# Blocks of 1 to 8 visible tiles: one version of the first half per core

**Profiler page.** How to read it: one execution, slowest core, us unless ns; L and a number is a source line. 1 busy time by engine, 2 the same in 40 slices (tenths; PEclk the granted TensorE clock), 3 DMA queues, 4 the chain that set the end, 5 groups by cost and what they waited for, 6 DMA issues and landing times.

```text
span 701.4 us, 6340 instructions; the slowest of 8 cores (687.7 to 701.4 us)
## 1 busy us (share of the span) xinstructions
PE 557.6 (79%) x2060; PEld 349.8 (50%) x2060; DVE 378.9 (54%) x788; ACT 263.4 (38%) x618; POOL 193.8 (28%) x166
## 2 busy tenths in 40 slices
PE   7999999999989999758578488398497486576665
PEld 6887788988756897524134135144153132222211
DVE  3856944386545423873654754744843834734343
ACT  5836226400554551243333343333423423432324
POOL 4203003411320130423323242252153153243320
PEclk9899899899999998979979989989799799899999
DMA  8914403500350659599999999999999999999994
GB/s 224 299 41 127 113 0 84 157 1 0 81 160 7 234 148 339 163 321 334 337 339 341 332 335 340 329 346 334 324 338 339 339 334 342 333 334 333 337 342 175
DMA packets 32145, 170.70 MB, mean 243 GB/s; under 512 B 3952, under 2 KB 4464, under 8 KB 15088
## 3 DMA queue, kind: packets, MB, share of 16 engines
q0 software_dynamic: 18576, 134.23, 56.7%
q1 hardware_dynamic: 13536, 36.07, 17.3%
HBM read 169.76 MB, written 0.52 MB: 243 GB/s over the span
## 4 chain that ended last, share of the span: by engine, by line
PE 44%; DMA 37%; DVE 12%; issue 3%; ACT 3%; POOL 1%; SPq 0%; DVEq 0%; ACTq 0%; POOLq 0%
DMA UV<-uv,IDX 35%; PE PS L587 11%; PE PS L331 11%; PE PS L329 9%; PE PS L382 4%; DVE WL L839 2%; DVE JUNK L1095 1%; PE PS L490 1%; PE PS L450 1%; PE PS L522 1%; PE PS L438 1%; DMA XRAW<-x_t 1%; DMA WRAW<-w_in 1%; ACT DIAG L776 1%; DVE PROD L872 1%
## 5 line engine op out<-in xcount | busy, mean ns | idle before, releaser
L587 PE MATMUL PS<-UV,DIAG 128*128 128x512 f32 x512 | 254.7, 641 | 121.5 <-ACT DIAG L776 121.3
L1095 DVE SCALAR_TENSOR_TENSOR JUNK<-UV,N 128x1024 f32<-128x1024 f32 x128 | 155.2, 1224 | 181.9 <-DMA UV<-uv,IDX 180.4
L587 PEld LDWEIGHTS PS<-UV,DIAG 128*128 128x128 f32 x512 | 97.7, 202 | 275.9 <-ACT DIAG L776 182.6
L1155 POOL DMA_INDIRECT UV<-uv,IDX x127 | 134.2, 1057 | 285.0 <-PE PS L587 241.4
L770 ACT ACTIVATE GELU<-DOT 128x1 f32<-128x1 f32 x128 | 25.7, 201 | 196.3 <-DVE JUNK L1095 196.3
L1120 POOL TENSOR_TENSOR WL<-WRAW,WH 128x512 fp32r<-128x512 f32 x26 | 38.1, 1473 | 126.9 <-ACT WH L608 126.6
L331 PE MATMUL PS<-WH,XH 128*128 128x512 f32 x152 | 61.8, 407 | 5.9 <-DVE WL L839 3.4
L331 PE MATMUL PS<-WL,XH 128*128 128x512 f32 x152 | 60.4, 397 | 0.0
L331 PE MATMUL PS<-WH,XL 128*128 128x512 f32 x152 | 60.2, 396 | 0.0
L776 ACT ACTIVATE DIAG<-consts,COEF 128x128 f32<-128x128 f32 x128 | 51.4, 401 | 4.2
L839 DVE TENSOR_TENSOR WL<-WRAW,WH 128x512 fp32r<-128x512 f32 x30 | 33.8, 1172 | 32.0 <-ACT WH L608 31.9
(11 more groups left out here) (211 smaller groups left out, 595.5 us busy)
## 6 DMA issues: line engine op xcount, KB each, us to landing
WRAW<-w_in SPq DMA_DIRECT2D x56, 256.0 KB, 5.6
WQ<-w_q SPq DMA_DIRECT2D x4, 2048.0 KB, 19.9
XRAW<-x_t SPq DMA_DIRECT2D x16, 256.0 KB, 10.0
WO<-w_out SPq DMA_DIRECT2D x2, 2048.0 KB, 12.6
UV<-uv,IDX POOLq DMA_INDIRECT x127, 19.6
SUB<-sub_t SPq DMA_DIRECT2D x2, 512.0 KB, 11.0
masks<-level_masks SPq DMA_DIRECT2D x1, 512.0 KB, 6.1
kmask<-key_mask SPq DMA_DIRECT2D x1, 512.0 KB, 9.3
```

The source lines that it names most:

```text
L587: mm = pe.matmul(bank(2 + i), DIAG[n % 4][:, :], UV[n % RING][:, D + i * 512:D + (i + 1) * 512], start=False, stop=n == SLOTS - 1)
L1095: dve.scalar_tensor_tensor(out=JUNK[n % 2][:, :], in0=UV[n % RING][:, 0:D], scalar=1.0, in1=N2[:, :], op0=ALU.mult, op1=ALU.mult, accum_ou ...
L1155: pool.indirect_dma_start(UV[n % RING][:, :], None, uv, bass.IndirectOffsetOnAxis(ap=IDX[:, n:n + 1], axis=0)).then_inc(uv_in[n % RING], 16)
```

**Old kernel.**

| what | value |
|---|---|
| median of 3 runs | 705.05 us |
| the profiled execution: its time, its span on the slowest core (core 6) | 703.37 us, 701.4 us |
| spans of cores 0 to 7 | 687.7, 695.4, 698.8, 696.0, 698.6, 692.9, 701.4, 696.6 us |
| mean granted clock of cores 0 to 7 | 0.945, 0.944, 0.939, 0.941, 0.931, 0.930, 0.926, 0.924 |
| busy on core 6: TensorE, VectorE, ScalarE, GpSimd | 79%, 54%, 38%, 28% |
| chain that ended last, by engine | PE 44%, DMA 37%, VectorE 12% |
| gather queue (q0) | 18,576 packets, 134.23 MB |

**Computes.**

```python
n1 = rmsnorm(x, norm_mix_w)                       # x: (1024 tokens, 1024)
proj = n1 @ w_in                                  # 7 sections of 512 columns: Q F I G of HGRN2, Q K V of attention
# HGRN2: S_t = diag(f_t) S_(t-1) + (1 - f_t) outer i_t ; o_t = S_t^T q_t    (causal, 4 heads)
# attention: softmax(q1 k1) - lam * softmax(q2 k2), key chunk <= query chunk (chunks of 64, 4 heads)
h = x + concat(hgrn2, attention) @ w_out
n2 = rmsnorm(h)
# PEER, 8 heads: scores of n2 @ w_query against 2 x 128 sub-keys, top 16 of 16,384 experts
ue, ve = u[idx], v[idx]                           # 128 experts for each token, 8 KB for one expert's u and v
y = h + sum(g * gelu(ue . n2) * ve)
out = rmsnorm_final(y)
```

**Change tried.** Core c now computes block `BLOCK_OF[c]`: blocks 7, 0, 6, 1, 5, 2, 4, 3 on cores 0 to 7, and works on only the block number plus one tiles that hold tokens. For SyncE, TensorE, ScalarE and VectorE the first half is written out eight times, and each engine branches on the core's number to its version. With one to four tiles F and DK have one token part, of 128 to 512 columns, with more a second one of 128 to 512. The state from earlier tiles is left out for one tile. GpSimd's first half, the weights and the second half stay as they were.

```diff
+BLOCK_OF = (7, 0, 6, 1, 5, 2, 4, 3)
+class Plan:
+    def __init__(self, tiles):
+        self.tiles, self.tokens = tiles, tiles * P
+        self.widths = [512, self.tokens - 512] if tiles > 4 else [self.tokens]
+        halves = len(self.widths)
+        self.groups = [(s, g) for s in ORDER
+                       for g in range(HEADS * halves if s in (F_, DK_) else tiles if s in (I_, DV_) else 1)]
...
+        def by_place(eng, name, body):
+            place = nc.partition_id([eng.engine])
+            def choose(lo, hi):
+                if hi - lo == 1:
+                    body(Plan(BLOCK_OF[lo] + 1))
+                    return
+                mid = (lo + hi) // 2
+                with eng.If(place < mid):
+                    choose(lo, mid)
+                with eng.Else():
+                    choose(mid, hi)
+                eng.sem_inc(placed[name], 1)
+            choose(0, CORES)
...
-            for k in range(KD):
-                sp.dma_start(XRAW[:, k, half(1)], x_t[:, k, half(1)]).then_inc(x2_in[k], 16)
+            def stage1(p):
+                if p.tiles > 4:
+                    for k in range(KD):
+                        sp.dma_start(XRAW[:, k, half(1)], x_t[:, k, half(1)]).then_inc(x2_in[k], 16)
...
+            by_place(sp, "sp", stage1)
...
-                        mm = pe.matmul(bank(group_bank(n)), w[:, k, h * P:(h + 1) * P], x[:, ts, k, :], start=first, stop=last)
+                            mm = pe.matmul(bank(p.bank(n))[:, 0:p.widths[ts]], w[:, k, h * P:(h + 1) * P],
+                                           x[:, ts, k, 0:p.widths[ts]], start=first, stop=last)
...
-            for g in range(1, 6):
+                for g in range(1, min(6, p.tiles)):
                     project(I_, g)
...
-            for g in range(4):
-                project(DV_, g)
-                att_scores(g)
+                for g in range(4):
+                    if g < p.tiles:
+                        project(DV_, g)
+                    att_scores(g)
...
+            by_place(pe, "pe", stage1)
...
-    for c in range(CORES):
-        own, before = x[c * P:(c + 1) * P], c * P
+    for b in BLOCK_OF:
+        own, before = x[b * P:(b + 1) * P], b * P
         laid = np.concatenate([own, x[:before][::-1], np.zeros((T - P - before, D), np.float32)])
```

More of the change, by code:

```diff
@@ L48, with feature_tile, columns, bank @@
 ORDER = (F_, Q_, I_, DQ_, DK_, G_, DV_)
-GROUPS = [(s, g) for s in ORDER for g in (range(8) if s in (F_, I_, DK_, DV_) else range(1))]
-GROUP = {sg: n for n, sg in enumerate(GROUPS)}
 FIRST = 4
-F_BANKS = (0, 1, 2, 3, 4, 5, 0, 1)
+BLOCK_OF = (7, 0, 6, 1, 5, 2, 4, 3)
 DVE_CHUNKS = (1, 2, 4, 5, 7)
-def feature_tile(s, g):
-    return (g % HEADS, g // HEADS) if s == F_ else (g // 2, g % 2)
 def half(i):
     return slice(512 * i, 512 * (i + 1))
[L68 to L79, removed]
+class Plan:
[5 more added lines that the diff above has]
+                       for g in range(HEADS * halves if s in (F_, DK_) else tiles if s in (I_, DV_) else 1)]
+        self.group = {sg: n for n, sg in enumerate(self.groups)}
+        self.f_groups = HEADS * halves
+    def feature_tile(self, s, g):
+        if len(self.widths) == 1:
+            return g, 0
+        return (g % HEADS, g // HEADS) if s == F_ else (g // 2, g % 2)
+    def columns(self, i):
+        return slice(512 * i, 512 * i + self.widths[i])
+    def bank(self, n):
+        if self.tiles > 4:
+            return (0, 1, 2, 3, 4, 5, 0, 1)[n] if n < 8 else (n - 6) % 3
+        return n if n < 5 else (n - 5) % 3
+    def evacuator(self, n):
+        return "dve" if self.groups[n][0] in (F_, DK_) else "act"
+    def evacuated(self, n):
+        return self.evacuator(n), sum(self.evacuator(m) == self.evacuator(n) for m in range(n + 1))
+    def w_free(self, c):
+        before, k = c // KD - 1, c % KD
+        return k == KD - 1, (sum(s in ORDER[:before + 1] for s, _ in self.groups) if k == KD - 1
+                             else before * (KD - 1) + k + 1)
 def spread(ap, axis, n):
@@ L301, in _ @@
[L301 to L310, removed]
+            def stage1(p):
+                if p.tiles > 4:
+                    for k in range(KD):
+                        sp.dma_start(XRAW[:, k, half(1)], x_t[:, k, half(1)]).then_inc(x2_in[k], 16)
+                for dst, src in ((consts[:, :], cst), (lb_in[:, :, :], lb), (lam_in[:, :, :], lam), (hg_gain[:, :], hg_norm),
+                                 (da_gain[:, :], da_norm), (ffn_col[:, :], norm_ffn_t)):
+                    sp.dma_start(dst, src).then_inc(consts_in, 16)
+                for dst, src in ((masks[:, :, :], level_masks), (kmask[:, :], key_mask)):
+                    sp.dma_start(dst, src).then_inc(masks_in, 16)
+                for c in range(KD, 7 * KD):
+                    wait_all(sp, low_parts(c - KD))
+                    load_w(c)
+                sp.wait_ge(hg_mask, HEADS)
+                for dst, src in ((XN, x_n), (ffn_w, norm_ffn)):
+                    sp.dma_start(dst[:, :], src).then_inc(x_own_in, 16)
+                sp.dma_start(SUB[1][:, :, :], sub_t[:, 1, :, :]).then_inc(sub_in[1], 16)
+                who, count = p.evacuated(p.group[DK_, p.f_groups - 1])
+                sp.wait_ge(out_of[who], count)
+                sp.dma_start(SUB[0][:, :, :], sub_t[:, 0, :, :]).then_inc(sub_in[0], 16)
+                sp.wait_ge(proj_done, p.group[DV_, min(3, p.tiles - 1)] + 1)
+                for i in range(2):
+                    sp.dma_start(WO[i][:, :, :], w_out[:, i, :, :]).then_inc(wo_in[i], 16)
+                sp.wait_ge(proj_done, len(p.groups))
+                for i in (0, 1, 2, 3):
+                    if i == 1:
+                        sp.wait_ge(at_tr, HEADS)
+                    sp.dma_start(WQ[i][:, :, :], w_q[:, i, :, :]).then_inc(wq_in[i], 16)
+                sp.wait_ge(at_o, 1)
+                sp.dma_start(fin_w[:, :], norm_fin).then_inc(fin_in, 16)
@@ L335, in wait_bank @@
[L335 to L357, removed]
@@ L359, in turn_own @@
-            def turn_own(n, b):
-                pe.wait_ge(q_raw, n + 1)
-                for h in range(HEADS):
[L363 to L415, removed]
-                for h in range(HEADS):
-                    mm = pe.transpose(tiles(4 + b % 4)[:, h, :], F[:, h, (b + 1) * P:(b + 2) * P], ident)
-                mm.then_inc(kt_tr, 1)
@@ L494, in att_turn @@
-            def att_turn(h):
-                pe.wait_ge(at_comb, h + 1)
-                if h == 0:
-                    pe.wait_ge(at_max, 2 * HEADS)
-                elif h >= 2:
-                    pe.wait_ge(at_t, h - 1)
-                for j in range(TT):
-                    mm = pe.transpose(tiles(4 + 2 * (h % 2), 2)[:, j, :], P0[h][:, j * P:(j + 1) * P], ident)
-                mm.then_inc(at_tr, 1)
-            for g in range(4):
-                project(DV_, g)
-                att_scores(g)
@@ L524, in _, with stage1, passes, product @@
-            mm.then_inc(at_o, 1)
+            def stage1(p):
+                def passes():
+                    return (WH, XH), (WH, XL), (WL, XH)
+                def product(n, k):
+                    s, g = p.groups[n]
+                    for j, (w, x) in enumerate(passes()):
+                        first, last = k == 0 and j == 0, k == KD - 1 and j == 2
+                        if s in (F_, DK_):
+                            h, ts = p.feature_tile(s, g)
+                            mm = pe.matmul(bank(p.bank(n))[:, 0:p.widths[ts]], w[:, k, h * P:(h + 1) * P], x[:, ts, k, 0:p.widths[ts]],
+                                           start=first, stop=last)
+                        else:
+                            mm = pe.matmul(bank(p.bank(n)), x[:, g // 4, k, g % 4 * P:(g % 4 + 1) * P], w[:, k, :], start=first,
+                                           stop=last)
+                    return mm
+                def wait_bank(n):
+                    for m in range(n - 1, -1, -1):
+                        if p.bank(m) == p.bank(n):
+                            who, count = p.evacuated(m)
+                            pe.wait_ge(out_of[who], count)
+                            return
+                def project(s, g, between=None):
+                    n, sec = p.group[s, g], ORDER.index(s) * KD
+                    wait_bank(n)
+                    last_group = n + 1 == len(p.groups) or p.groups[n + 1][0] != s
+                    for k in range(KD):
+                        if g == 0:
+                            wait_all(pe, low_parts(sec + k))
+                        mm = product(n, k)
+                        if k == KD - 1:
+                            mm.then_inc(proj_done, 1)
+                        elif last_group:
+                            mm.then_inc(w_used, 1)
+                        if k == 3 and between:
+                            between()
+                def turn_own(n, b):
+                    pe.wait_ge(q_raw, n + 1)
+                    for h in range(HEADS):
```

(291 more changed lines are left out.)

541 lines of the change are left out of this document (201 added, 340 removed).

**Forecast.** TensorE was taken to bound the kernel up to about 290 us, then the expert gather. From 705 us, 15 us gained in the gather less 3 us for branches and weight loads gave 693 us, range 681 to 708.

**Effect.** Change in run time: +1.2%.

The kernel with the change takes 713.37 us (median of 4 runs, 707.62 to 715.23), the kernel before on the same chip 704.32 us (702.69 to 706.03): a ratio of 1.0115, 95% interval 1.0086 to 1.0144. The kernel is slower by 8 us by the ratio and by 9 us by the medians, where 12 us less were forecast, and its time lies outside the range given. On another chip, in the last experiment, the same kernel was level with the one before: 0.9987 (0.9949 to 1.0025).

A forecast was written before the change was run, and what follows sets the result against it.

The forecast's parts named there:

- What bounds the stages: Whole kernel: TensorE bounds up to about 290 us, then the expert gather, 134 MB per core near 335 GB/s.
- Neighbours share a memory path: Expert gather: a core whose neighbour is done moves about 375 GB/s instead of 335, worth 6 to 12% of the rate.
- The early start of the neighbour: Gather: the one-tile neighbour starts 130 us ahead, leaving the eight-tile core alone for its last 130 us; gain taken 15 us.
- Three us for branches and for weight loads beside the neighbour's gather: Eight-tile core: 3 us given back from the 15 us gain, for branching and for loading weights while the neighbour gathers.
- The forecast of the other side: Gather: 335 GB/s limits each core's own transfers, so the long core gains nothing; 709 us with branches and contention; slower 0.17.

The follow-up runs named there:

- the last experiment: The change, unchanged, rerun on a third chip beside the kernel with one jump out for core 0: 698.41 us, 0.9987 of the kernel before; one jump out 684.91 us, 0.9830.

**Why the prediction was wrong.**

The change came out at 1.0115 times the kernel before, and the prediction said 693 us from 705, 0.983. **The main cause is the exit from the branches: the core with eight tiles leaves its version by three jumps (taken branches, over the code of other versions), and TensorE stands still for 23.2 us before the output product, which is on the path that sets the end.** The trace has the three branches themselves, 7.9, 8.3 and 8.4 us long. With three jumps made one the kernel took 0.9758 and 0.9830 of the time before, on two other chips, and the wait was 5.1 and 5.5 us; on the second of these chips the change with its three jumps took 0.9987.

- **What bounds the stages: right.** The long core does all of its first half and its whole gather. It set the end, 25 us behind the next core.
- **Neighbours share a memory path: right, and larger.** The prediction read 375 GB/s for a core left alone, from the last stretch before the change. Core 0 went from 336 to 410 GB/s when core 1 stopped, and up to 421 later; core 4 went from 349 to 425 when core 5 stopped, while core 0 was past its own step. The Trainium skill states this in "HBM Reference", section "Specifications (TRN2)": two cores share a domain's bandwidth, about 358 GB/s each when both stream and about 425 alone; the trace agrees on the second figure (421) and lies below the first (335 for gathered rows of 8 KB).
- **The early start of the neighbour: too large, and made up for by luck.** 130 us were taken, with the long core alone for as long at the end. Core 1 issued its first gather at 196.1 us, 86 us earlier than before the change (281.8 us); its own jumps, 7.8 us in and 13.3 us out on TensorE, are an estimated 20 us of what is missing. It was 108 us ahead of core 0 (303.8 us), which the exit had held back, and core 0 ran alone from about 590 to 688 us, at 406 GB/s on average. The shorter time alone and the higher rate nearly cancel: core 0's gathers took 17.0 us less, where 15 were taken.
- **Three us for branches and for weight loads beside the neighbour's gather: this is the step that failed.** No loss to the neighbour's gather is seen: the long core's last attention product began at 254.5 us, within the 250.5 to 260.8 us of the cores before (257.0 us for the same block). The branches cost 23.2 us at the exit: with all versions on eight tiles, so that nothing but the branches and the order of blocks is left, the kernel is 1.0287 times the one before, 20 us more.
- **The term has a form, and it was in the diff.** Eight versions in a tree of `If` and `Else` put code between a version's end and what follows. Core 0's version is the first, so it enters without a jump (ScalarE's wait 2.4 us) and leaves by three; the last version enters by three (21.6 us) and leaves without a wait. On TensorE all cores follow the count, 5.0 to 9.3 us for a jump after the change, where branches not taken took 0.07 to 0.10 us. The Trainium skill states in "Runtime: NRT & Kernel Launch", section "Instruction fetch mechanics", that a taken branch to code outside the window that is held forces a DMA fetch before execution goes on. The traces agree: core 0 has 33 instruction packets before, 39 with one jump out and 51 with three, and a jump takes 4.9 to 5.9 us with almost no other transfers; they show no size of the window. Not each jump costs as much: on ScalarE the first of core 0's three jumps out passed in 0.5 us, the other two took 8.7 and 7.7 us.
- **The forecast of the other side named the wrong mechanism.** It said that each core's own transfers are limited at 335 GB/s, 709 us. The time came out near there, at 713 us, for another reason; beside a finished neighbour cores moved up to 425 GB/s.

The sum, as it was on the first chip's two profiled executions: +23.2 us at the exit, -17.0 us in the gather, -6.0 us to the end of attention, whose cause is open, and +2.9 us in the tail: +3.1 us of span. The median moved by 9 us, and 6 us of that are not in the sum, because the profiled execution of the change was the fastest of its four, 6 us under their median. That the change was level with the kernel before on another chip (0.9987, 0.9949 to 1.0025) fits a gain and a loss of nearly the same size; what part the chips have in the difference is open. That the kernel with one jump out came to 0.983 there, the ratio that was forecast, is in part chance: its jump still cost more than the 3 us given.

The bulk load of 8 MB that is issued just before the exit (WQ, the weights of the PEER queries) is a third of the wait and not its cause: with the load held back until the engines are past the branches, 15.3 us of 23.2 were left, and the kernel took 0.9858 of the time before.

**What to carry to other kernels.**

Count the jumps on the path of the slowest core, in and out of every branch. In these traces a jump of core 0's TensorE took 5 to 6 us with the DMA engines nearly idle, and 6 to 9 us with a bulk load beside it. Each level of nested branches adds one, and the version that sets the end should leave by the fewest: one in place of three was worth 11 us here on the same chip. Whether jumps can be placed in idle time was not tried. Before a core's transfers are called saturated at a flat rate, look at its neighbour: a stretch in which one of the two is done shows what the other can move. A change that relieves seven cores of eight is still judged on the eighth.

**What was not expected of the hardware.**

- A jump over a version's code takes TensorE 4.9 to 5.9 us with the DMA engines at 6 GB/s, and 6.0 to 8.7 us while 8 MB load. The Trainium skill's "Advanced Engine Details and Errata", section "Control Flow Timing", gives about 51 and 108 ns for a branch; branches not taken, at 65 to 95 ns on TensorE of core 0, are of that size, and a jump over a version's code is not.
- The waits and the chain name this time only "issue". It has a name in the rows of the line that holds the `If`: on TensorE the taken branch itself lasts as long as the jump. On ScalarE its row is under 0.1 us, and the wait follows it.
- A core alone on its memory path gathers at up to 421 GB/s where it had 335 beside its neighbour, 26% more, and the busy share of its DMA engines does not tell the two apart: 1.00 at 336 and at 410 GB/s.
